# The seam of mLSTM and attention in a one-core layer step: output weights fetched early into six slots, another order of copies, one product for the last decay

## The diff under test

The output weights get six raw slots in place of four. The first four chunks are fetched once the query weights are split, two more once the key and value weights are, the last two in attention round 1; ScalarE makes the high halves of the first six chunks around the last mLSTM step, and VectorE the low halves in attention round 1, where it also waits for the mLSTM stage's last stores. ScalarE's and VectorE's queues take the copies at the seam in another order. The constants are made before the key copy of tile 0. In round 1 the first half of the query projection stands ahead of the first scores. In the mLSTM rounds, four products that spread the last decay of each head over 128 partitions become one, of a row of ones with a 4 x 4 diagonal that VectorE makes.

```diff
--- before.py
+++ after.py
...
-    m_dec = sb("m_dec", [HEADS, 1])
+    m_dec, w_last = sb("m_dec", [HEADS, 1]), sb("w_last", [HEADS, HEADS])
...
-    ROW_STEPS, ROW_ACTS, FIN_STEPS = 8, 4, 11
+    ROW_STEPS, ROW_ACTS, FIN_STEPS = 9, 4, 11
...
-            if on_round(r, NT):
+            if on_round(r, NT) or on_round(r, NT + 1):
                 yield
...
+            if on_round(r, NT):
+                yield
             if exists(i):
...
-            if on_round(r, NT + 1):
+            if on_round(r, NT) or on_round(r, NT + 1):
                 yield
...
-                for h in range(HEADS):
-                    ins = pe.matmul(COLS[:, 3 * HEADS + h:3 * HEADS + h + 1], pick[:, h, :], rows[:, W, m - 1:m], start=True, stop=True)
-                ins.then_inc(cols_ps, 1)
+                pe.matmul(COLS[:, 3 * HEADS:4 * HEADS], ones_row[:], w_last[:], start=True, stop=True).then_inc(cols_ps, 1)
...
-            if on_round(r, NT + 1):
+            if exists(i):
+                reached(dve, row_act, i * ROW_ACTS + 3)
+                all_of(dve, cols_ps, i - 1)
+                dve.tensor_scalar(w_last[:], ident[0:HEADS, 0:HEADS], rows[:, W, n - 1:n], None, ALU.mult).then_inc(row_step, 1)
+            if on_round(r, NT) or on_round(r, NT + 1):
                 yield
             if exists(j):
 
...
+    sb = Place(nc, "a_", Q_LO_AREA, K_LO_AREA)
+    wo_raw += [sb(f"wo_raw{n}", [P, D]) for n in (4, 5)]
...
+    WO_SLOTS = 6
...
-        for c in range(KC):
-            slot = c % 4
-            sp.wait_ge(w_lo_made, KC)
...
-            if c < HEADS:
-                sp.dma_start(wo_raw[slot][:], w_out[c * P:(c + 1) * P, :]).then_inc(wo_in[slot // 2], 16)
-            else:
-                for g in range(KVH):
-                    row = MW + (g * GRP + HEAD_AT[c - HEADS]) * HD
-                    sp.dma_start(wo_raw[slot][g * HD:(g + 1) * HD, :], w_out[row:row + HD, :]).then_inc(wo_in[slot // 2], 16)
...
+        def load_out_weights(chunks):
+            for c in chunks:
+                slot = c % WO_SLOTS
+                reached(sp, wo_lo_made, c - WO_SLOTS + 1)
+                if c < HEADS:
+                    sp.dma_start(wo_raw[slot][:], w_out[c * P:(c + 1) * P, :]).then_inc(wo_in[slot // 2], 16)
+                else:
+                    for g in range(KVH):
+                        row = MW + (g * GRP + HEAD_AT[c - HEADS]) * HD
+                        sp.dma_start(wo_raw[slot][g * HD:(g + 1) * HD, :], w_out[row:row + HD, :]).then_inc(wo_in[slot // 2], 16)
+
+        sp.wait_ge(w_lo_made, KC)
+        load_out_weights(range(4))
+        sp.wait_ge(w_lo_made, W_PIECES)
+        load_out_weights(range(4, WO_SLOTS))
+        yield
+        sp.dma_start(out_k[1][0:P - DEC, :], cache_k[DEC:P, :]).then_inc(kept_out, 16)
+        sp.dma_start(out_v[1][0:P - DEC, :], cache_v[DEC:P, :]).then_inc(kept_out, 16)
 
         def body(r, slot):
             if exists(r + 2):
                 all_of(sp, kv_ps, r)
                 load_hT(tile_at(r + 2, slot))
+            if on_round(r, 1):
+                load_out_weights(range(WO_SLOTS, KC))
             if exists(r):
...
-                sp.dma_start(out_k[which][P - rows:P, :], kv[0:rows, slot, 0:KVW]).then_inc(last_out, 16)
...
+                sp.dma_start(out_k[which][P - rows:P, :], kv[0:rows, slot, 0:KVW]).then_inc(kept_out, 16)
...
-        def wo_halves():
-            act.wait_ge(*m.heads_done)
-            act.wait_ge(*m.out_done)
-            act.wait_ge(*m.state_out)
-            for c in range(KC):
-                act.wait_ge(wo_in[c % 4 // 2], 32 if c < HEADS else 96)
-                act.activation(wo_hi[:, c, :], wo_raw[c % 4][:], ACT.Copy).then_inc(wo_hi_made, 1)
+        def out_weights_hi(chunks):
+            for c in chunks:
+                act.wait_ge(wo_in[c % WO_SLOTS // 2], 32 if c < HEADS else 64 if c < WO_SLOTS else 96)
+                act.activation(wo_hi[:, c, :], wo_raw[c % WO_SLOTS][:], ACT.Copy).then_inc(wo_hi_made, 1)
...
+            if c == HALF - 1:
+                yield
...
         take_q(tile_at(0, 0))
+        act.wait_ge(*m.o_ps)
+        for stored in m.hT_out:
+            act.wait_ge(*stored)
+        out_weights_hi(range(4))
         yield
...
-                act.wait_ge(w_lo_made, W_PIECES)
+                if on_round(r, 2):
+                    act.wait_ge(wo_lo_made, WO_SLOTS)
...
             if on_round(r, 0):
-                wo_halves()
+                out_weights_hi(range(4, WO_SLOTS))
+            if on_round(r, 1):
+                out_weights_hi(range(WO_SLOTS, KC))
...
+            if on_round(r, 1):
+                hT_loaded(pe, cur)
+                all_of(pe, q_sb, 0)
+                project_q(cur, first)
+                pe.wait_ge(*m.weighted)
+                pe.wait_ge(*m.cols_sb)
             if exists(mid.i):
                 all_of(pe, qT_sb, mid.i)
                 all_of(pe, kT_sb, mid.i)
-                if on_round(r, 1):
-                    pe.wait_ge(*m.weighted)
-                    pe.wait_ge(*m.cols_sb)
                 score(mid, 0)
-            if exists(cur.i):
+            if exists(cur.i) and not on_round(r, 1):
                 hT_loaded(pe, cur)
                 reached(pe, added, (r - 3) * 2 + 1)
-                if on_round(r, 1):
-                    all_of(pe, q_sb, 0)
                 project_q(cur, first)
...
             if on_round(r, 2):
-                pe.wait_ge(wo_lo_made, KC)
+                pe.wait_ge(wo_lo_made, HALF)
             if exists(old.i):
                 all_of(pe, q_sb, r if exists(r) else NT)
                 all_of(pe, mix_lo, old.i, 2)
                 project_out(0, first)
             if exists(mid.i):
                 turn_s(mid, 0)
+            if on_round(r, 2):
+                pe.wait_ge(wo_lo_made, KC)
             if exists(old.i):
                 project_out(0, second).then_inc(o0_ps, 1)
                 all_of(pe, kv_sb, r if exists(r) else NT)
...
+        def out_weights_lo(chunks):
+            for c in chunks:
+                dve.wait_ge(wo_hi_made, c + 1)
+                dve.tensor_tensor(wo_lo[:, c, :], wo_raw[c % WO_SLOTS][:], wo_hi[:, c, :], ALU.subtract).then_inc(wo_lo_made, 1)
+
...
             if exists(mid.i):
                 soften(mid, 0)
+            if on_round(r, 1):
+                dve.wait_ge(*m.out_done)
+                dve.wait_ge(*m.state_out)
+                out_weights_lo(range(2))
             if exists(old.i):
                 split_mix(old)
             if exists(cur.i) and not on_round(r, 0):
...
+            if on_round(r, 1):
+                out_weights_lo(range(2, WO_SLOTS))
...
+            if on_round(r, 0):
+                constants()
             if exists(cur.i):
...
-            if on_round(r, 0):
-                constants()
-                for c in range(KC):
-                    dve.wait_ge(wo_hi_made, c + 1)
-                    dve.tensor_tensor(wo_lo[:, c, :], wo_raw[c % 4][:], wo_hi[:, c, :], ALU.subtract).then_inc(wo_lo_made, 1)
+            if on_round(r, 1):
+                out_weights_lo(range(WO_SLOTS, KC))
...
         @block.sync
         def _(sp):
             m, a = mlstm.sync(sp), attention.sync(sp)
+            next(m)
+            next(a)
             next(m)
             next(a)
             whole(m)
...
```

More of the change, by code:

```diff
@@ L841, in attention_programs @@
     outT = [m.acc[:, 2 * n:2 * n + 2, :].rearrange("p a (b t) -> p (a b) t", t=P) for n in (0, 1)]
-    dist_made, consts_in, const_sb, cache_out, last_out = sems("dist_made consts_in const_sb cache_out last_out")
+    dist_made, consts_in, const_sb, kept_out = sems("dist_made consts_in const_sb kept_out")
     wq_in, wkv_in, (w_hi_made, w_lo_made) = sems("wq_in0 wq_in1"), sems("wkv_in0 wkv_in1"), sems("w_hi_made w_lo_made")
-    wo_in, (wo_hi_made, wo_lo_made) = sems("wo_in0 wo_in1"), sems("wo_hi_made wo_lo_made")
+    wo_in, (wo_hi_made, wo_lo_made) = sems("wo_in0 wo_in1 wo_in2"), sems("wo_hi_made wo_lo_made")
     hT_in, heads_loaded, x_sum_in = sems("hT_in0 hT_in1"), sems("heads_in0 heads_in1"), sems("x_sum_in0 x_sum_in1")
@@ L892, in sync @@
         yield
-        for c in range(KC):
-            slot = c % 4
-            sp.wait_ge(w_lo_made, KC)
-            reached(sp, wo_lo_made, c - 4 + 1)
-            if c < HEADS:
-                sp.dma_start(wo_raw[slot][:], w_out[c * P:(c + 1) * P, :]).then_inc(wo_in[slot // 2], 16)
-            else:
-                for g in range(KVH):
-                    row = MW + (g * GRP + HEAD_AT[c - HEADS]) * HD
-                    sp.dma_start(wo_raw[slot][g * HD:(g + 1) * HD, :], w_out[row:row + HD, :]).then_inc(wo_in[slot // 2], 16)
-        sp.dma_start(out_k[1][0:P - DEC, :], cache_k[DEC:P, :]).then_inc(cache_out, 16)
-        sp.dma_start(out_v[1][0:P - DEC, :], cache_v[DEC:P, :]).then_inc(cache_out, 16)
+        def load_out_weights(chunks):
[15 more added lines that the diff above has]
+        sp.dma_start(out_v[1][0:P - DEC, :], cache_v[DEC:P, :]).then_inc(kept_out, 16)
```

(7 more changed lines are left out.)

## What the kernel has to compute

```python
h = _rmsnorm(x, g_mix)
q_m, k_m, v_m, o_m, i_pre, f_pre, q_a, k_a, v_a = _split_cols(h @ w_in)
# mLSTM, 4 heads of 128, by chunks
num = s @ v + w_inter * (q @ c)
den = sum(s) + w_inter * (q @ n)
h_til = num / max(|den|, exp(-mt))
c_new, n_new = w_c * c + (w_s * k).T @ v, w_c * n + sum(w_s * k)
h_m = sigmoid(o_m) * _rmsnorm(h_til, g_head)
# attention, 8 query heads of 64 on 2 key heads, window of 128, ALiBi and sinks
o_a = _swa_attention(q_a, k_a, v_a, q_pos, k_pos, sinks)
x = x + concatenate([h_m, o_a]) @ w_out
```

## Baseline

| | before |
|---|---|
| median of 3 runs | 2873.52 us (2872.09 to 2873.86) |
| profiled execution's own time | 2874.65 us |
| its span | 2872.8 us |
| PE busy | 2747.2 us (96%) |
| DVE busy | 1370.8 us (48%) |
| ACT busy | 745.0 us (26%) |
| PE busy in the stretch 60 to 530 us | 470.00 of 470.00 us |

### One profiled run, no edit

One profiled execution on the slowest core, in us unless ns is written; L12 is line 12 of the kernel. 1 busy time (PEld: TensorE's weight loads), 2 busy tenths in 40 slices (PEclk: granted clock), 3 DMA queues, 4 the chain that ended last, 5 costly groups with the idle time before them and its releaser, 6 DMA issues. The chain is left out here.

```text
span 2872.8 us, 36823 instructions
## 1 busy us (share of the span) xinstructions
PE 2747.2 (96%) x14439; PEld 2344.8 (82%) x14439; DVE 1370.8 (48%) x2033; ACT 745.0 (26%) x1425; POOL 76.0 (3%) x163
## 2 busy tenths in 40 slices
PE   7999999869999969999999999899999999997998
PEld 6988988748778757888888887798989898985887
DVE  6656656544444444534434445444444434344443
ACT  4333333333333332111211212212121111113332
POOL 0000000000000000000000000000000000000110
PEclk9999999879999989999999999899999999998999
DMA  5121121342222231111111112411111111114221
GB/s 191 52 77 51 51 77 39 106 144 85 96 83 84 69 117 56 52 37 58 44 44 58 37 51 87 151 45 44 44 44 44 45 42 51 37 66 167 83 75 42
DMA packets 90430, 202.92 MB, mean 71 GB/s; under 512 B 9656, under 2 KB 47640, under 8 KB 90360
## 3 DMA queue, kind: packets, MB, share of 16 engines
q1 hardware_dynamic: 89160, 197.63, 20.7%
q0 software_dynamic: 1200, 4.33, 0.4%
HBM read 153.59 MB, written 48.44 MB: 70 GB/s over the span
## 5 line engine op out<-in xcount | busy, mean ns | idle before, releaser
L98 PE MATMUL f_up<-f_hT_hi,f_up_hi 128*128 128x352 f32 (+1 forms) x1280 | 451.5, 353 | 10.9 <-DVE f_hT_lo L1662 10.9
L100 PE MATMUL f_up<-f_hT_hi,f_up_lo 128*128 128x352 f32 (+1 forms) x1280 | 450.3, 352 | 0.0
L99 PE MATMUL f_up<-f_hT_lo,f_up_hi 128*128 128x352 f32 (+1 forms) x1280 | 450.0, 352 | 0.0
L1684 DVE TENSOR_TENSOR f_acc<-f_acc,f_down 128x1024 f32<-128x1024 f32 (+1 forms) x272 | 331.7, 1220 | 224.7 <-PE f_down L100 223.5
L98 PE MATMUL f_down<-f_down_hi,f_uT_hi 128*128 128x512 f32 x1088 | 425.8, 391 | 0.0
L100 PE MATMUL f_down<-f_down_hi,f_uT_lo 128*128 128x512 f32 x1088 | 425.0, 391 | 0.0
L99 PE MATMUL f_down<-f_down_lo,f_uT_hi 128*128 128x512 f32 x1088 | 425.0, 391 | 0.0
L1695 DVE TENSOR_TENSOR f_u<-f_u 128x704 f32<-128x704 f32 (+1 forms) x80 | 82.0, 1025 | 541.1 <-ACT f_u L1563 541.1
L98 PEld LDWEIGHTS f_up<-f_hT_hi,f_up_hi 128*128 128x128 f32 x1280 | 241.8, 189 | 35.6 <-issue 6.6
L99 PEld LDWEIGHTS f_up<-f_hT_lo,f_up_hi 128*128 128x128 f32 x1280 | 241.9, 189 | 23.5
L1563 ACT ACTIVATE f_u<-f_up 128x704 f32<-128x704 f32 (+1 forms) x80 | 69.2, 865 | 736.4 <-PE f_up L100 736.4
(11 more groups left out here) (338 smaller groups left out, 4422.2 us busy)
## 6 DMA issues: line engine op xcount, KB each, us to landing
f_raw<-in_w_up SPq DMA_DIRECT2D x64, 512.0 KB, 3.7
f_raw<-in_w_down SPq DMA_DIRECT2D x64, 512.0 KB, 3.5
hT_hi_kept<-m_hT_hi SPq DMA_DIRECT2D x17, 512.0 KB, 5.0
hT_lo_kept<-m_hT_lo SPq DMA_DIRECT2D x17, 512.0 KB, 5.8
a_hT_hi<-hT_hi_kept SPq DMA_DIRECT2D x17, 512.0 KB, 3.6
a_hT_lo<-hT_lo_kept SPq DMA_DIRECT2D x17, 512.0 KB, 4.4
m_x<-in_x_prompt SPq DMA_DIRECT2D x16, 512.0 KB, 4.3
a_x_sum<-in_x_prompt SPq DMA_DIRECT2D x16, 512.0 KB, 3.5
```

The lines of the kernel that those rows point to most:

```text
L98: eng.matmul(out, lh(k), rh(k), start=f, stop=False)
L99: eng.matmul(out, lh(k), rl(k), start=False, stop=False)
L100: ins = eng.matmul(out, ll(k), rh(k), start=False, stop=e)
L1684: dve.tensor_tensor(acc[0:t.n, n, :], acc[0:t.n, n, :], down_ps[n % 2][0:t.n, :], ALU.add).then_inc(added, 1)
```

## Timing with the edit

The kernel now needs 1.1% less time.

| | before | after |
|---|---|---|
| median of 4 runs each | 2873.18 us | 2841.82 us (2832.2 to 2844.97) |
| ratio after / before | | 0.9886, 95% interval 0.9865 to 0.9908 |
| span of the profiled execution | 2872.8 us | 2837.4 us |
| PE busy | 2747.2 us | 2721.6 us |

The kernel is faster by 1.1%. Two marks on TensorE's timeline divide the gain: the last product for the last decay, with which the mLSTM rounds end, and the first scores of attention round 2, where the seam is over.

What follows compares the result with a forecast made beforehand. The prediction took TensorE to set the pace of the first phase, standing still at the seam between mLSTM and attention rounds. It summed 2873.5 - 19 (seam) - 12 (last decay product) = 2842 us, range 2834 to 2856 us.

Steps and rivals of the forecast that it cites:

- two terms: About 19 us from the seam between mLSTM and attention rounds, and 12 us from the last decay's single product.
- One product in place of four: mLSTM rounds, 17 tiles: two matmul records instead of eight save about 0.72 us of 0.96 each, 12 us in all.
- a term that it left at nothing: mLSTM rounds: TensorE taken as without gaps; only matmul time counted, with no gain from the clock.
- The idle chain at the seam: Mixer seam: loads and first ScalarE halves leave the chain, the store stays; round 2 begins near 591 instead of 611, about 19 us.
- the one of 22.0 us: TensorE's wait at the seam before the second scores, behind the state store, output-weight loads and VectorE's eight splits.
- the very number forecast: Seam, attention round 1: TensorE runs dry at about 573; two splits, one copy and share release the first turning at about 581.
- I expect the store to return at about 576 to 577 as before: Seam: VectorE waits for the state store in round 1; constants move ahead of the last finish, the long split behind it.
- TensorE's gap of 4.5 us: TensorE's wait at the seam before the first scores; its projection is moved ahead.
- The forecast's way to a slower kernel: Product waits about 1 us each round for VectorE; state store slips some 5 us, seam wins nothing: about 2883 us; slower: 0.02.

## Afterwards

### Why the prediction was right, and by which two errors

The total was forecast almost exactly, 2842 against 2841.82 us, but it is the sum of two terms that were off in opposite directions, one 6 us too small and one 4 us too large. That the total came out so close is in good part luck.

The main cause of the measured 31 us is twofold. The one product for the last decay, put alone into the kernel before, brought it from 2873.8 to 2855.8 us and the end of the mLSTM rounds forward by 18.2 us. The new seam between the mLSTM and the attention rounds, with the old four products, brought it to 2855.5 us. In the trace of the full change the first part is 18.4 us and the second 14.7 us.

**One product in place of four, forecast at 12 us and measured at 18.4: right in kind, too small.** The matmul time was nearly right: 0.67 us a round instead of the forecast 0.72, 10.7 us in all. What the forecast missed is the clock, a term that it left at nothing. TensorE was busy throughout, so the trace was read as if nothing else could be won there; but with the four products it fell to half clock four times between 110 and 530 us and once before that, and each time the round took 1.6 us longer (32.0 against 30.4 us), about 8 us in all.

With one product there was no such stretch in three of four traces and one in the fourth; with four products in one run with the others, in either form, there were three or four up to 510 us in each of three traces. The run of products on four partitions (the spread of the gate rows, three small transposes, the decay) lasted 2.1 us with four products and 1.4 us with one. Issuing the new product four times in a row brought three stretches back; keeping the old four but putting the full-width transposes between them and the rest removed them all up to the last round. So the falls go mostly with the four products in one run and not with their one-column operand. That it is the run's length which lets the clock fall is likely but not shown: merging or moving the products also changed the length of a round (29.7 us with one, 30.7 us with the products moved, 30.4 us in the kernels with the falls), and in two of the kernels with falls these came exactly 153.5 us, five rounds, apart, so the timing may have a part.

The Trainium skill, "TensorE: Matmul & The Clock Gate", section "What's actually happening", says that the gate sets the array's clock to half or full rate by how busy the array has been lately. The traces agree where TensorE stood still: at the old seam, idle from 590 to 600 us, it was granted 0.50 of the full clock. In the mLSTM rounds the fall (0.83 over 10 us) came while the profile counted TensorE as busy without a gap (10.00 of 10.00 us).

**The idle chain at the seam, forecast to give 19 us: right in kind, 4 us too large.** The chain was read rightly from the profile: a state store, then the loads, then eight splits, then the first masked scores. It was also right that the store stays in the chain and that waits ahead of the two turnings of scores would replace the one of 22.0 us. The first of them is 8.0 us, the very number forecast (TensorE dry at 573, first turning at 581), but by luck: on the forecast's time scale, that is with the 18.4 us of the mLSTM rounds added back, TensorE ran dry at 579.5 and the turning came at 587.6, both over 6 us late.

The step that failed is "I expect the store to return at about 576 to 577 as before"; on that scale it returned at 583.5. Counted from the last decay product, the wait for the store ended 38.0 us later before the change (538.40 to 576.40) and 45.1 us later after it (519.96 to 565.02). The forecast looked at VectorE's new order alone. The store was late because of ScalarE, whose queue now has the first high halves of the output weights ahead of the last tile's squares, and the weights came late: 14.4 us from issue to landing, in place of 6.4 before the change. With those halves moved behind the squares and the query copy, attention round 2 began 5.8 us earlier and TensorE's 5.5 us wait ahead of the first scores was gone; the seam was then 20.5 us shorter than before the change, about the 19 us forecast. And the loads were late because they were issued 1.1 us behind a store of 512 separate words; without the two stores of that kind the loads landed in 5.1 us, VectorE's wait fell from 8.3 to 1.2 us, and the seam was shorter by 13.3 us, 5.8 of them from ScalarE's stand and 7.5 from the return of the stores.

**Half of the query projection was moved ahead of the first scores,** to fill TensorE's gap of 4.5 us there. It did run in the old gap, but the gap moved behind it: TensorE then waited 5.5 us for the query copy that stood behind the weights on ScalarE.

**The forecast's way to a slower kernel didn't come.** It was that the new product waits in each round for VectorE's extra step, and that the state store slips behind constants and weight loads with nothing won at the seam. VectorE's extra step took 0.21 us, and TensorE waited for it nowhere in the rounds. The store did slip, by 7 us, but the seam still gave 14.7 us.

What stays open: the medians of the two parts alone add to 36 us and the whole gave 31. By the marks up to round 2's first scores they nearly add up (18.2 and 16.1 us alone, 33.1 together), so most of the difference lies behind the seam. The changed kernels vary by up to 13 us from run to run, with other half-clock stretches each time in the later phases too, so the difference isn't to be explained from these runs. Also open is why the clock fell behind the small products in some rounds and not in others, and whether the length of the run or of the round decides it.

### What to carry to other kernels

An engine that the profile shows as fully busy can still lose time to its clock: read the granted clock in short windows beside the busy share, and where it dips without a wait, look for a run of small products just before, and merge them where you can. Breaking the run up took the dips away here up to the last round but won no time (0.9941 of the kernel before, against 0.9934 with the products unbroken), because the round grew by 0.32 us. When loads are pulled forward, ask two things: what they are issued behind (a 2 KB store of single words made 512 KB loads take 14.4 us in place of 5.1) and what stands behind their consumer in its queue, because an engine that waits early also holds up everything that it has yet to do.

### What the runs showed of the hardware

- The cost of a small float32 product hardly depended on its moving columns: eight records took 0.96 us with one column and with four, and 1.00 us with 128 (start to start). One product in place of four, two records, took 0.29 us.
- The clock fell without any idle time of TensorE, behind 2.1 us of back-to-back products with four partitions of input. Behind 1.4 us of them it fell once in four traces.
- A DMA of 2 KB that moves single words delayed the 512 KB loads issued behind it (14.4 us to landing; 5.1 without it). With another such DMA among them the last stores were done 8.6 us after the last issue (556.41 to 565.02), without it about 2 us after (551.67 to 553.72).
